# Differential attention in a hybrid encoder layer: a dense half group between scores and transposes, and the product two blocks on

## The chip, the cores and the metric

The kernel runs on one core of one Trainium2 chip. The metric is device time in microseconds (us) of one execution; a median over several executions is compared.

The engines are TensorE (PE; its weight loads are PEld), VectorE (DVE), ScalarE (ACT), GpSimd (POOL) and SyncE (SP, which here only issues DMAs). Each runs its own instructions in order; they wait for one another through semaphores.

## The reference, cut to what matters

One layer with 1024 tokens and 1024 channels, in float32. Only branch A, the differential attention, is touched by the change: 8 heads, each with two sets of queries and keys of width 64 and values of width 128.

```
h = layer_norm(x);  proj = h @ w_in
qa, ka, va, qb, kb, vb, ga, gb = split(proj)
# branch A, per head, 128-query blocks, chunk-causal mask, relative bias:
s = q_m . k_m * scale + bias           (m = 0, 1)
p_m = softmax(s)
attn = p_0 - lam * p_1
o = attn @ v;   o = o * rsqrt(mean(o^2) + eps) * subln_g * 0.8
# branch B: banded attention with sinks (16 heads)
merged = sigmoid(ga) * (ya @ w_branch_a) + sigmoid(gb) * (yb @ w_branch_b)
h = layer_norm(alpha * h + merged @ w_out);  squared-ReLU MLP;  layer_norm
```

## The kernel before, in words

**Precision.** Every dense product takes float32 apart into a high and a low part (tiles named `_hi` and `_lo`) and adds three matmuls: high by high, low by high, high by low (`three`, L472, recorded as L474 to L476). ACT writes a high part by a copy, DVE or POOL the low part by a subtraction.

**Dense groups.** The columns of `w_in` are cut in tiles of 128. A tile makes two groups of 24 matmuls, one for each half of the 1024 tokens, in one of two PSUM banks (`GEMM`); a half group is 12 matmuls. For each tile SP loads the weights (L336), ACT makes the high part (L725, `split_weights`) and POOL the low part (L959). A group's result is evicted by ACT (`group_hi`, L734) and, for queries and keys, also by DVE (`qk_lo`, L1065), which frees the bank.

**Branch A.** The loop runs over 8 heads h and 8 query blocks i (step n = 8 h + i). Block i sees (i + 1) tiles of 128 keys. While head h is computed, the twelve half groups that make the queries, keys and values of head h + 1 are laid between its pieces: `HALVES = [2, 1, 1, 1, 1, 2, 2, 2]` per block (counted by `at`). In head 7 they belong to tiles of branch B: one for keys, one for values, and the first halves of two for queries. The engines' queues in one block, before:

- PE: first scores of block i (`block_a(0)`, L510, up to 512 keys); transposes of block i - 1's probabilities (L498); for i >= 4 the second scores (`block_a(1)`); the half groups; the product of block i - 1 with the values (`attend_a`, L542, L543, one bank `PV`); in block 0 also the transposes of the head's values.
- DVE: adds the bias to the scores and takes the maximum (L1159, one per m and score block; L1164 joins two, L1165 negates); subtracts for the low part of block i - 1's transposes (`batch_lo`, L1060); waits for the exponentials; reciprocal and coefficient (L1173, L1174); combines both softmaxes (L1176); low parts of the half groups (L1075); adds the halves of block i - 1's product (`sum_halves`, L1137); in block 0 the low part of the values.
- ACT: evicts block i - 1's transposes (`batch_hi`, L731); two exponentials (L826); evicts the half groups; scales and squares the rows of block i - 1's product (`out_rows`, L806, L809), whose store it issues; in block 0 the values; after blocks 1, 4 and 6 the next tile's weights (L725).

Score blocks use three PSUM banks in turn (`SC`): a pair of scores waits for `scores_read >= units[1] - 2`, so that the bank of its second unit has been read by L1159 (L505). Transposes use two banks (`TR`), each reused once its low part has been taken (L496). A product waits until DVE has added the halves of the one before (`pv_read`).

**Storage.** `res` holds the normalised input until SP has stored it (`h_spill`, L393); branch B writes there later, and ACT waits for these stores (`spilled`, L849) between the branches. `pT` holds the transposed probabilities, high and low, once.

Of the kernel before, what the change touches and what calls it, by code (L numbers as in the profile page):

```python
# [8 lines left out]
F32R = mybir.dt.float32r  # L9
# [68 lines left out]
for _h in range(A_HEADS):  # L78
    for _i in range(NT):
        if _i == 0:  # L80
            if _h > 0:
                BATCHES += [("pa", _h - 1, NT - 1, b) for b in range(2)]
            BATCHES += [("va", _h, b) for b in range(2)]
        else:
            BATCHES += [("pa", _h, _i - 1, b) for b in range(1 + (_i - 1) // 4)]
BATCHES += [("pa", A_HEADS - 1, NT - 1, b) for b in range(2)]
# [15 lines left out]
def program(nc, x, ln_in_g, ln_in_b, rel_bias, w_in, lambda_q1, lambda_k1, lambda_q2, lambda_k2, subln_g, sinks,  # L102
# [6 lines left out]
    with ExitStack() as ctx:  # L109
# [10 lines left out]
        aux = [nc.alloc_sbuf_tensor_at(f"aux{i}", [P, 2, SEQ], F32, offset=y_at + (i * KT + 6) * SEQ * 4) for i in range(2)]  # L120
        hT = [sb("hT_hi", [P, KT, SEQ], F32R), sb("hT_lo", [P, KT, SEQ], F32R)]
        res = sb("res", [P, NT, DM])
        mix = sb("mix", [P, 4, SEQ])
# [15 lines left out]
        v_side = [t[:, 7, :].rearrange("p (t c) -> p t c", t=NT) for t in y]  # L139
        pT = [y[1][:, 4 + r, :].rearrange("p (t q) -> p t q", q=P) for r in range(2)]  # L140
        pT_b = [[t[:, slot, 0:768] for t in y] for slot in (3, 6)]
# [29 lines left out]
        sums = small[:, 54:58].rearrange("p (s m) -> p s m", s=2)  # L171
        inv = small[:, 58:62].rearrange("p (s m) -> p s m", s=2)
        coef = small[:, 62:64]
# [132 lines left out]
        def batch_views(batch, part):  # L306
# [3 lines left out]
            if kind == "pa":  # L310
                _, h, i, b = batch
                c = min(4, i + 1 - 4 * b)
                return [(pT[part][:, 4 * b:4 * b + c, :], bank[:, 0:c, :])]
            if kind == "pb":
# [156 lines left out]
        def _(pe):  # L471
# [63 lines left out]
            def attend_a(h, i):  # L535

                n = h * NT + i
                pe.wait_ge(tr_lo, BATCH[("pa", h, i, i // 4)] + 1)
                if n:
                    pe.wait_ge(pv_read, n)  # L540
                for t in range(i + 1):
                    pe.matmul(PV[:, 0:2 * P], pT[0][:, t, :], v_a[:, t, :, :], start=t == 0, stop=False)  # L542
                    mm = pe.matmul(PV[:, 0:P], pT[1][:, t, :], v_a[:, t, 0, :], start=False, stop=t == i)  # L543
                mm.then_inc(pv_done, 1)

            for h in range(A_HEADS):
                at = 0
                for i in range(NT):
                    if i == 0:
                        pe.wait_ge(freed_dve, freed(False, LAST[TILE[("ka", h)]]))  # L550
                    def block_a(c):
                        scores([SCORE[("a", h, i, m, c)] for m in range(2)], h % 2,
                               [([t[:, h % 2, i * P:(i + 1) * P] for t in q], slice(c * HALF, min((c + 1) * HALF, (i + 1) * P)), 0)])

                    block_a(0)
# [159 lines left out]
        def _(act):  # L715
# [84 lines left out]
            def out_rows(n, h, i):  # L800

                act.wait_ge(pv_read, n + 1)
                act.wait_ge(inv_ready, n + 1)
                if n >= 4:
                    act.wait_ge(o_stored[n % 4], 16 * (n // 4))
                act.activation(o_rows[:, n % 4, :], o_sum[:, n % 2, 0:P], ACT.Copy, scale=inv[:, i % 2, 0:1]).then_inc(o_scaled, 1)  # L806
                if n >= 1:
                    act.wait_ge(sq_done, n)
                act.activation(unused[:, :], o_sum[:, n % 2, 0:P], ACT.Square, scale=inv[:, i % 2, 0:1],  # L809
                               accum_out=sq_sum[:, i, h:h + 1]).then_inc(sq_done, 1)  # L810
                if n >= 1:
                    store_rows(n - 1)

            def prev_a(h, i, steps=NT):
                return (h, i - 1) if i else (h - 1, steps - 1)

            for h in range(A_HEADS):
                at = 0
                for i in range(NT):
                    prev = prev_a(h, i)  # L820
                    if prev[0] >= 0:
                        for b in range(1 + prev[1] // 4):
                            batch_hi(("pa",) + prev + (b,))
                    act.wait_ge(max_ready, h * NT + i + 1)
                    for m in range(2):
                        e = act.activation(s_a[:, i % 2, m, 0:(i + 1) * P], s_a[:, i % 2, m, 0:(i + 1) * P], ACT.Exp,  # L826
                                           bias=neg_max[:, i % 2, m:m + 1], accum_out=sums[:, i % 2, m:m + 1])
                    e.then_inc(exp_done, 1)
                    for _ in range(HALVES[i]):
# [3 lines left out]
                    if prev[0] >= 0:  # L833
                        out_rows(prev[0] * NT + prev[1], *prev)
                    if i == 0:
                        for b in range(2):
                            batch_hi(("va", h, b))
# [4 lines left out]
            out_rows(A_HEADS * NT - 1, A_HEADS - 1, NT - 1)  # L842
# [6 lines left out]
            act.wait_ge(spilled, 16 * NT)  # L849

# [197 lines left out]
        def _(dve):  # L1048
# [91 lines left out]
            for h in range(A_HEADS):  # L1140
# [4 lines left out]
                for i in range(NT):  # L1145
                    slot = i % 2
                    prev = (h, i - 1) if i else (h - 1, NT - 1)
                    chunks = 1 + i // 4
# [16 lines left out]
                    dve.tensor_scalar(neg_max[:, slot, :], mx[:, slot, :, 0], -1.0, None, ALU.mult).then_inc(max_ready, 1)  # L1165
                    if prev[0] >= 0:
                        for b in range(1 + prev[1] // 4):
                            batch_lo(("pa",) + prev + (b,))

                    dve.wait_ge(exp_done, step + 1)  # L1170
                    if step >= 2:
                        dve.wait_ge(sq_done, step - 1)
                    link(dve.reciprocal(inv[:, slot, :], sums[:, slot, :]))  # L1173
                    link(dve.scalar_tensor_tensor(coef[:, slot:slot + 1], sums[:, slot, 0:1], neg_lam, inv[:, slot, 1:2], ALU.mult, ALU.mult))  # L1174
                    p = [s_a[:, slot, m, 0:(i + 1) * P] for m in range(2)]
                    dve.scalar_tensor_tensor(p[0], p[1], coef[:, slot:slot + 1], p[0], ALU.mult, ALU.add).then_inc(probs_ready, 1)  # L1176
                    dve.sem_inc(inv_ready, 1)
                    for _ in range(HALVES[i]):
# [3 lines left out]
                    if prev[0] >= 0:  # L1182
                        sum_halves(step - 1)
                    if i == 0:
                        for b in range(2):
                            batch_lo(("va", h, b))
            for b in range(2):
                batch_lo(("pa", A_HEADS - 1, NT - 1, b))

            sum_halves(A_HEADS * NT - 1)  # L1190
            for b in range(2):
# [196 lines left out]
```

## Time and profile before

| what | value |
|---|---|
| median of 3 runs | 1929.89 us (1929.71 to 1931.53) |
| the profiled execution, its own time | 1934.76 us |
| its span, first to last instruction | 1932.9 us |
| PE matmuls | 1835.3 us, 95% of the span |
| DVE, ACT, POOL | 906.2, 609.7, 504.3 us (47%, 32%, 26%) |
| mean granted TensorE clock | 0.987 of full speed |
| DMA | 117.88 MB, mean 61 GB/s |

The profile gives one execution. A view of waits says which engine's line stood still for which other's, in total, how often, and for how long at most. A timeline lists instructions in order with start, duration, engine, line, operation and tiles. Branch A lies between about 84 and 565 us, branch B between 565 and 764 us.

### The profile page before, as it was taken

The numbers are of one execution on the slowest core, as the hardware profiler recorded it, in microseconds if no ns is written. First come the engines' busy times: TensorE is split into PE (matmuls) and PEld (weight loads), VectorE is DVE, ScalarE is ACT, GpSimd is POOL, SyncE is SP. The second block draws the span as 40 slices with busy tenths as digits, with TensorE's granted clock in tenths as the row PEclk, the third lists the DMA queues.
The fourth block names the chain that finished last, engine by engine and source line by source line (L and its number), as shares of the span: only waits on it lengthen the run. The fifth ranks groups of instructions, "written<-read, shape, count | busy, mean of one in ns | idle before, by whom it ended". The sixth has DMA issues, their size and how long they took to land.

```text
span 1932.9 us, 24565 instructions
## 1 busy us (share of the span) xinstructions
PE 1835.3 (95%) x9174; PEld 1508.9 (78%) x9174; DVE 906.2 (47%) x2051; ACT 609.7 (32%) x1336; POOL 504.3 (26%) x306
## 2 busy tenths in 40 slices
PE   3899999999989998999999999999999999999996
PEld 2777777777768887888888878788888888888884
DVE  7266666676655554111432365434343333334347
ACT  4355555555545555220222221211111111111104
POOL 5111111110113333222221210533222333333224
PEclk9999999999989998999999999999999999999998
DMA  4511111111111100124322350221111111121102
GB/s 161 199 52 32 46 34 34 44 46 33 32 38 31 31 23 23 51 70 138 120 80 66 98 196 1 76 73 48 54 43 43 43 43 43 44 72 47 43 0 87
DMA packets 143109, 117.88 MB, mean 61 GB/s; under 512 B 23285, under 2 KB 129965, under 8 KB 143021
## 3 DMA queue, kind: packets, MB, share of 16 engines
q1 hardware_dynamic: 133804, 112.51, 18.4%
q10 hardware_dynamic: 9216, 4.20, 0.8%
q8 instruction: 55, 0.90, 0.2%
q14 instruction: 34, 0.27, 0.0%
HBM read 99.87 MB, written 21.53 MB: 63 GB/s over the span
## 4 chain that ended last, share of the span: by engine, by line
PE 63%; DVE 4%; ACT 2%; issue 1%; POOL 0%; POOLq 0%; DVEq 0%
PE bank L474 20%; PE bank L475 20%; PE bank L476 20%; ACT mix L866 2%; PE bank L498 1%; DVE mix L1213 1%; PE bank L510 1%; DVE small L1218 1%; DVE res L1095 1%; DVE y_lo L1060 0%; DVE y_lo L1075 0%; ACT y_hi L744 0%; DVE res L1344 0%; ACT y_hi L731 0%; POOL res L964 0%
## 5 line engine op out<-in xcount | busy, mean ns | idle before, releaser
L474 PE MATMUL bank<-hT_hi,w_hi 128*128 128x512 f32 x1312 | 528.7, 403 | 11.6 <-ACT res L750 5.1
L475 PE MATMUL bank<-hT_lo,w_hi 128*128 128x512 f32 x1312 | 516.9, 394 | 0.0
L476 PE MATMUL bank<-hT_hi,w_lo 128*128 128x512 f32 x1312 | 516.7, 394 | 0.0
L959 POOL TENSOR_TENSOR w_lo<-w_raw,w_hi 128x1024 fp32r<-128x1024 f32 x67 | 161.6, 2411 | 710.6 <-ACT w_hi L725 710.5
L474 PEld LDWEIGHTS bank<-hT_hi,w_hi 128*128 128x128 f32 x1312 | 249.6, 190 | 71.9 <-issue 10.2
L476 PEld LDWEIGHTS bank<-hT_hi,w_lo 128*128 128x128 f32 x1312 | 249.7, 190 | 54.2
L475 PEld LDWEIGHTS bank<-hT_lo,w_hi 128*128 128x128 f32 x1312 | 250.0, 191 | 48.8
L474 PE MATMUL bank<-y_hi 128*128 128x512 f32 (+1 forms) x604 | 228.6, 378 | 3.2 <-DVE small L1344 2.6
L475 PE MATMUL bank<-y_lo,y_hi 128*128 128x512 f32 (+1 forms) x604 | 225.8, 374 | 0.0
L476 PE MATMUL bank<-y_hi,y_lo 128*128 128x512 f32 (+1 forms) x604 | 225.8, 374 | 0.0
L1327 DVE TENSOR_TENSOR res<-res,bank 128x512 f32<-128x512 f32 x224 | 154.0, 688 | 141.2 <-PE bank L476 141.2
L1313 DVE TENSOR_SCALAR mix<-bank 128x512 f32<-128x512 f32 x64 | 44.2, 691 | 256.6 <-PE bank L476 256.6
L1027 POOL TENSOR_TENSOR y_lo<-mix,y_hi 128x2048 fp32r<-128x2048 f32 x16 | 74.2, 4636 | 253.1 <-ACT y_hi L934 253.1
L474 PEld LDWEIGHTS bank<-y_hi 128*128 128x128 f32 x604 | 113.9, 189 | 24.6 <-DVE small L1344 3.8
L938 ACT ACTIVATE y_hi<-mix 128x512 fp32r<-128x512 f32 x64 | 40.5, 632 | 285.4 <-DVE mix L1315 285.4
L476 PEld LDWEIGHTS bank<-y_hi,y_lo 128*128 128x128 f32 x604 | 113.9, 189 | 20.1
L475 PEld LDWEIGHTS bank<-y_lo,y_hi 128*128 128x128 f32 x604 | 113.9, 189 | 20.0
L1031 POOL TENSOR_TENSOR y_lo<-mix,y_hi 128x512 fp32r<-128x512 f32 x64 | 83.1, 1299 | 167.8 <-ACT y_hi L938 167.8
L826 ACT ACTIVATE mix<-mix,small 128x256 f32<-128x256 f32 (+7 forms) x128 | 98.2, 769 | 62.9 <-DVE small L1165 62.9
L934 ACT ACTIVATE y_hi<-mix 128x2048 fp32r<-128x2048 f32 x16 | 30.7, 1917 | 264.8 <-PE bank L476 263.1
L1159 DVE CUSTOM_DVE_ANT_0 mix<-bank,aux 128x512 f32<-128x512 f32 (+2 forms) x192 | 99.1, 553 | 28.7 <-PE bank L510 26.8
L475 PE MATMUL bank<-y_lo,w_hi 128*128 128x512 f32 x256 | 99.6, 389 | 0.0
(132 smaller groups left out, 2634.5 us busy)
## 6 DMA issues: line engine op xcount, KB each, us to landing
w_raw<-in_w_in_dram SPq DMA_DIRECT2D x100, 256.0 KB, 3.3
w_raw<-in_w_ff_dram SPq DMA_DIRECT2D x64, 256.0 KB, 3.0
mix<-in_w_ff_dram SPq DMA_DIRECT2D x16, 1024.0 KB, 7.2
bias_rows<-bias_line SPq DMA_DIRECT2D x3, 1536.0 KB
res<-in_x_dram SPq DMA_DIRECT2D x8, 512.0 KB, 8.0
h_spill<-res SPq DMA_DIRECT2D x8, 512.0 KB, 6.7
o_spill<-o_buf ACTq DMA_DIRECT2D x64, 64.0 KB, 1.6
w_raw<-in_w_branch_b_dram SPq DMA_DIRECT2D x16, 256.0 KB, 3.9
```

The lines of the kernel that those rows point to most:

```text
L474: pe.matmul(bank, lhs[0], rhs[0], start=start, stop=False)
L475: pe.matmul(bank, lhs[0], rhs[1], start=False, stop=False)
L476: return pe.matmul(bank, lhs[1], rhs[0], start=False, stop=stop)
L826: e = act.activation(s_a[:, i % 2, m, 0:(i + 1) * P], s_a[:, i % 2, m, 0:(i + 1) * P], ACT.Exp, bias=neg_max[:, i % 2, m:m + 1], accum_out ...
L866: e = act.activation(s_b[:, slot, c, first:193], s_b[:, slot, c, first:193], ACT.Exp, bias=neg_max4[:, slot, c:c + 1], accum_out=sums4[:, ...
L938: act.activation(u[0][:, slot, n, cols], u_full[:, n, cols], ACT.Copy).then_inc(u_hi, 1)
L959: pool.tensor_tensor(w[1][:, n % 2], w_raw[:, :, :], w[0][:, n % 2].bitcast(F32), ALU.subtract).then_inc(w_lo_done, 1)
L1027: pool.tensor_tensor(w2[1][:, slot], w2_raw, w2[0][:, slot].bitcast(F32), ALU.subtract).then_inc(w2_lo, 1)
L1031: pool.tensor_tensor(u[1][:, slot, n, cols], u_full[:, n, cols], u[0][:, slot, n, cols].bitcast(F32), ALU.subtract).then_inc(u_lo, 1)
L1159: dve.tensor_tensor_reduce(out=s_a[:, slot, m, lo:hi], in0=SC[n % 3][:, 0:hi - lo], in1=bias_a[:, h % 2, off + lo:off + hi], scale=1.0, sc ...
L1313: dve.tensor_scalar(u_full[:, n, cols], GEMM[half][:, :], 0.0, None, ALU.max).then_inc(freed_dve, 1)
L1327: ins = dve.tensor_tensor(res[:, t, cols], res[:, t, cols], RING[g % 4][:, :], ALU.add)
```

## The change

Per block, PE now takes: first scores; the first half group; for i >= 4 the second scores; transposes of block i - 1; the product of block i - 2; in block 1 the transposes of the head's values; and then, where a block has two, the second half group. ACT and DVE are ordered to match: up to block 3 ACT takes the exponentials ahead of the block's first half group and the transposes, from block 4 on behind them; DVE's part from `batch_lo` to `sum_halves` stands behind the first half group's low part and ahead of the second's. Transposed probabilities get a second pair of buffers (`p_more`, laid over the first two token tiles of `res`), so ACT's wait for `spilled` moves ahead of branch A. Reciprocals get four slots instead of two. The last two products follow the loop.

```diff
@@ BATCHES (order of the transposes)
+        if _i > 0:
+            BATCHES += [("pa", _h, _i - 1, b) for b in range(1 + (_i - 1) // 4)]
+        elif _h > 0:
+            BATCHES += [("pa", _h - 1, NT - 1, b) for b in range(2)]
+        if _i == 1:
             BATCHES += [("va", _h, b) for b in range(2)]
...
+        p_more = nc.alloc_sbuf_tensor_at("p_more", [P, 2, SEQ], F32R, offset=y_at + 4 * KT * SEQ * 4)
...
-        pT = [y[1][:, 4 + r, :].rearrange("p (t q) -> p t q", q=P) for r in range(2)]
+        pT = [[t.rearrange("p (t q) -> p t q", q=P) for t in (s[:, r, :] for r in range(2))] for s in (y[1][:, 4:6, :], p_more)]
...
-        inv = small[:, 58:62].rearrange("p (s m) -> p s m", s=2)
+        inv = small[:, 136:144].rearrange("p (s m) -> p s m", s=4)
...
@@ block.tensor
-                pe.wait_ge(tr_lo, BATCH[("pa", h, i, i // 4)] + 1)
+                pe.wait_ge(tr_lo, max(BATCH[("pa", h, i, i // 4)], BATCH[("va", h, 1)]) + 1)
...
                     block_a(0)
-                    prev = (h, i - 1) if i else (h - 1, NT - 1)
-                    if prev[0] >= 0:
-                        pe.wait_ge(probs_ready, prev[0] * NT + prev[1] + 1)
-                        for b in range(1 + prev[1] // 4):
-                            transposes(("pa",) + prev + (b,))
-                    if i >= 4:
-                        block_a(1)
-                    for _ in range(HALVES[i]):
+                    step = h * NT + i
+                    for piece in range(HALVES[i]):
                         group(*ORDER[6 * (h + 1) + at // 2], range(at % 2 * 4, at % 2 * 4 + 4))
                         at += 1
-                    if prev[0] >= 0:
-                        attend_a(*prev)
-                    if i == 0:
-                        pe.wait_ge(freed_act, freed(True, LAST[TILE[("va", h)]]))
-                        for b in range(2):
-                            transposes(("va", h, b))
+                        if piece == 0:
+                            if i >= 4:
+                                block_a(1)
+                            if step >= 1:
+                                pe.wait_ge(probs_ready, step)
+                                for b in range(1 + (step - 1) % NT // 4):
+                                    transposes(("pa", (step - 1) // NT, (step - 1) % NT, b))
+                            if step >= 2:
+                                attend_a((step - 2) // NT, (step - 2) % NT)
+                            if i == 1:
+                                pe.wait_ge(freed_act, freed(True, LAST[TILE[("va", h)]]))
+                                for b in range(2):
+                                    transposes(("va", h, b))
...
-            attend_a(A_HEADS - 1, NT - 1)
+            for i in (NT - 2, NT - 1):
+                attend_a(A_HEADS - 1, i)
@@ block.scalar
+            act.wait_ge(spilled, 16 * NT)
             for h in range(A_HEADS):
                 at = 0
                 for i in range(NT):
+                    step = h * NT + i
+                    if i < 4:
+                        exp_a(h, i)
+                    for piece in range(HALVES[i]):
                         if at % 2:
                             group_hi(*ORDER[6 * (h + 1) + at // 2])
                         at += 1
+                        if piece == 0:
+                            if step >= 1:
+                                for b in range(1 + (step - 1) % NT // 4):
+                                    batch_hi(("pa", (step - 1) // NT, (step - 1) % NT, b))
+                            if i >= 4:
+                                exp_a(h, i)
+                            if step >= 2:
+                                out_rows(step - 2, (step - 2) // NT, (step - 2) % NT)
+                            if i == 1:
+                                for b in range(2):
+                                    batch_hi(("va", h, b))
                     if i in (1, 4, 6):
                         split_weights(3 * (h + 1) + (1, 4, 6).index(i) + 1)
...
@@ block.vector, behind the maximum of block i
+                    for piece in range(HALVES[i]):
                         if at % 2 and TILES[ORDER[6 * (h + 1) + at // 2][0]][0] not in FREED_BY_ACT:
                             qk_lo(*ORDER[6 * (h + 1) + at // 2])
                         at += 1
+                        if piece:
+                            continue
+                        if step >= 1:
+                            for b in range(1 + (step - 1) % NT // 4):
+                                batch_lo(("pa", (step - 1) // NT, (step - 1) % NT, b))
+                        dve.wait_ge(exp_done, step + 1)
+                        if step >= 4:
+                            dve.wait_ge(sq_done, step - 3)
...
+                        dve.scalar_tensor_tensor(p[0], p[1], coef[:, slot:slot + 1], p[0], ALU.mult, ALU.add).then_inc(probs_ready, 1)
+                        dve.sem_inc(inv_ready, 1)
+                        if step >= 2:
+                            sum_halves(step - 2)
+                        if i == 1:
+                            for b in range(2):
+                                batch_lo(("va", h, b))
...
```

## Rows read from the trace of the kernel before

**Rows 1.** Waits of PE in branch A: total us, times, longest us.

```profile
PE bank L498 <- DVE y_hi L1060: 9.0, 8, 1.2
PE bank L498 <- DVE mix L1176: 5.1, 16, 0.3
PE bank L510 <- DVE small L1159: 4.4, 16, 0.3
PE bank L542 <- DVE y_lo L1060: 2.2, 1, 2.2
PE bank L474 <- POOL w_lo L959: 2.1, 2, 1.9
```

**Rows 2.** PE's timeline in head 3: start us, us, engine line, op, tiles, [idle before].

```profile
268.15 0.39 PE L510 MATMUL bank<-y_hi 64*128 64x256 f32 x2
...
269.97 0.30 PE L498 MATMUL bank<-ident,mix 128*128 128x128 f32 x1 [1.20 <-DVE y_hi L1060]
...
273.17 0.44 PE L510 MATMUL bank<-y_hi 64*128 64x384 f32 x2
...
274.08 0.48 PE L474 MATMUL bank<-hT_hi,w_hi 128*128 128x512 f32 x1
...
276.92 0.28 PE L542 MATMUL bank<-y_hi,y_lo 128*128 128x256 f32 x1
...
300.21 0.44 PE L510 MATMUL bank<-y_hi 64*128 64x384 f32 x2
...
329.40 0.30 PE L498 MATMUL bank<-ident,mix 128*128 128x128 f32 x1 [1.20 <-DVE y_hi L1060]
```

**Rows 3.** DVE's timeline in head 3, and one row of head 7.

```profile
270.33 0.41 DVE L1159 CUSTOM_DVE_ANT_0 mix<-bank,aux 128x256 f32<-128x256 f32 x1
...
274.10 0.56 DVE L1159 CUSTOM_DVE_ANT_0 mix<-bank,aux 128x384 f32<-128x384 f32 x1 [0.36 <-PE bank L510]
...
275.18 0.17 DVE L1165 TENSOR_SCALAR small<-small 128x2 f32<-128x2 f32 x1
275.81 0.42 DVE L1060 TENSOR_TENSOR y_lo<-bank,y_lo 128x256 fp32r<-128x256 f32 x1 [0.46 <-ACT y_lo L731]
...
277.21 0.79 DVE L1174 SCALAR_TENSOR_TENSOR small<-small 128x1 f32<-128x1 f32 x1
...
279.50 0.68 DVE L1159 CUSTOM_DVE_ANT_0 mix<-bank,aux 128x512 f32<-128x512 f32 x1
...
290.27 0.68 DVE L1159 CUSTOM_DVE_ANT_0 mix<-bank,aux 128x512 f32<-128x512 f32 x1
...
292.48 2.14 DVE L1164 TENSOR_TENSOR small<-small 128x2 f32<-128x2 f32 x1
...
299.46 0.69 DVE L1159 CUSTOM_DVE_ANT_0 mix<-bank,aux 128x512 f32<-128x512 f32 x1 [0.21 <-PE bank L510]
...
550.56 1.75 DVE L1165 TENSOR_SCALAR small<-small 128x2 f32<-128x2 f32 x1
```

**Rows 4.** ACT's timeline ahead of branch A (first row) and in head 3.

```profile
80.06 1.06 ACT L725 ACTIVATE w_hi<-w_raw 128x1024 fp32r<-128x1024 f32 x1 [8.99 <-DMA w_raw<-in_w_in_dram]
...
268.52 1.06 ACT L731 ACTIVATE y_hi<-bank 128x512 fp32r<-128x512 f32 x2
...
275.68 0.60 ACT L826 ACTIVATE mix<-mix,small 128x384 f32<-128x384 f32 x1
...
277.12 0.60 ACT L742 ACTIVATE y_hi<-bank 128x512 fp32r<-128x512 f32 x1
```

**Rows 5.** POOL's timeline in head 3.

```profile
275.59 2.38 POOL L959 TENSOR_TENSOR w_lo<-w_raw,w_hi 128x1024 fp32r<-128x1024 f32 x1 [19.98 <-ACT w_hi L725]
292.21 2.40 POOL L959 TENSOR_TENSOR w_lo<-w_raw,w_hi 128x1024 fp32r<-128x1024 f32 x1 [14.23 <-ACT w_hi L725]
```

**Rows 6.** Busy time by stretch: window, length, engines (instructions), PEclk, DMA share, GB/s.

```profile
551.40:554.80 3.40, 3.40 (x10) 2.62 (x9) 0.96 (x4) 2.37 (x4) 0.89 (x1) 0.50 0.73 154
264.00:324.00 60.00, 57.51 (x336) 46.40 (x335) 39.23 (x111) 31.12 (x79) 8.00 (x4) 1.00 0.13 38
```

More of the change, by code:

```diff
@@ L79 @@
     for _i in range(NT):
-        if _i == 0:
-            if _h > 0:
-                BATCHES += [("pa", _h - 1, NT - 1, b) for b in range(2)]
+        if _i > 0:
[3 more added lines that the diff above has]
+        if _i == 1:
             BATCHES += [("va", _h, b) for b in range(2)]
-        else:
-            BATCHES += [("pa", _h, _i - 1, b) for b in range(1 + (_i - 1) // 4)]
 BATCHES += [("pa", A_HEADS - 1, NT - 1, b) for b in range(2)]
@@ L312, in batch_views @@
                 c = min(4, i + 1 - 4 * b)
-                return [(pT[part][:, 4 * b:4 * b + c, :], bank[:, 0:c, :])]
+                return [(pT[i % 2][part][:, 4 * b:4 * b + c, :], bank[:, 0:c, :])]
             if kind == "pb":
@@ L541, in attend_a @@
                 for t in range(i + 1):
-                    pe.matmul(PV[:, 0:2 * P], pT[0][:, t, :], v_a[:, t, :, :], start=t == 0, stop=False)
-                    mm = pe.matmul(PV[:, 0:P], pT[1][:, t, :], v_a[:, t, 0, :], start=False, stop=t == i)
+                    pe.matmul(PV[:, 0:2 * P], pT[i % 2][0][:, t, :], v_a[:, t, :, :], start=t == 0, stop=False)
+                    mm = pe.matmul(PV[:, 0:P], pT[i % 2][1][:, t, :], v_a[:, t, 0, :], start=False, stop=t == i)
                 mm.then_inc(pv_done, 1)
@@ L805, in out_rows @@
                     act.wait_ge(o_stored[n % 4], 16 * (n // 4))
-                act.activation(o_rows[:, n % 4, :], o_sum[:, n % 2, 0:P], ACT.Copy, scale=inv[:, i % 2, 0:1]).then_inc(o_scaled, 1)
+                act.activation(o_rows[:, n % 4, :], o_sum[:, n % 2, 0:P], ACT.Copy, scale=inv[:, i % 4, 0:1]).then_inc(o_scaled, 1)
                 if n >= 1:
                     act.wait_ge(sq_done, n)
-                act.activation(unused[:, :], o_sum[:, n % 2, 0:P], ACT.Square, scale=inv[:, i % 2, 0:1],
+                act.activation(unused[:, :], o_sum[:, n % 2, 0:P], ACT.Square, scale=inv[:, i % 4, 0:1],
                                accum_out=sq_sum[:, i, h:h + 1]).then_inc(sq_done, 1)
@@ L812, in out_rows, with exp_a @@
                     store_rows(n - 1)
-            def prev_a(h, i, steps=NT):
-                return (h, i - 1) if i else (h - 1, steps - 1)
+            def exp_a(h, i):
+                act.wait_ge(max_ready, h * NT + i + 1)
+                for m in range(2):
+                    e = act.activation(s_a[:, i % 2, m, 0:(i + 1) * P], s_a[:, i % 2, m, 0:(i + 1) * P], ACT.Exp,
+                                       bias=neg_max[:, i % 2, m:m + 1], accum_out=sums[:, i % 2, m:m + 1])
+                e.then_inc(exp_done, 1)
+            act.wait_ge(spilled, 16 * NT)
             for h in range(A_HEADS):
@@ L819, in _ @@
                 for i in range(NT):
[L820 to L829, printed above, removed]
+                    step = h * NT + i
+                    if i < 4:
+                        exp_a(h, i)
+                    for piece in range(HALVES[i]):
                         if at % 2:
@@ L832, in _ @@
                         at += 1
[L833 to L837, printed above, removed]
+                        if piece == 0:
[9 more added lines that the diff above has]
+                                    batch_hi(("va", h, b))
                     if i in (1, 4, 6):
@@ L841, in _ @@
                 batch_hi(("pa", A_HEADS - 1, NT - 1, b))
-            out_rows(A_HEADS * NT - 1, A_HEADS - 1, NT - 1)
+            for i in (NT - 2, NT - 1):
+                out_rows((A_HEADS - 1) * NT + i, A_HEADS - 1, i)
             store_rows(A_HEADS * NT - 1)
@@ L847, in _ @@
                 batch_hi(("vb", 0, b))
-            act.wait_ge(spilled, 16 * NT)
             def o_rows_b(s):
@@ L1165, in _ @@
                     dve.tensor_scalar(neg_max[:, slot, :], mx[:, slot, :, 0], -1.0, None, ALU.mult).then_inc(max_ready, 1)
[L1166 to L1178, printed above, removed]
+                    for piece in range(HALVES[i]):
                         if at % 2 and TILES[ORDER[6 * (h + 1) + at // 2][0]][0] not in FREED_BY_ACT:
@@ L1181, in _ @@
                         at += 1
[L1182 to L1186, printed above, removed]
+                        if piece:
[6 more added lines that the diff above has]
+                            dve.wait_ge(sq_done, step - 3)
+                        link(dve.reciprocal(inv[:, i % 4, :], sums[:, slot, :]))
+                        link(dve.scalar_tensor_tensor(coef[:, slot:slot + 1], sums[:, slot, 0:1], neg_lam, inv[:, i % 4, 1:2], ALU.mult, ALU.mult))
+                        p = [s_a[:, slot, m, 0:(i + 1) * P] for m in range(2)]
+                        dve.scalar_tensor_tensor(p[0], p[1], coef[:, slot:slot + 1], p[0], ALU.mult, ALU.add).then_inc(probs_ready, 1)
[5 more added lines that the diff above has]
+                                batch_lo(("va", h, b))
             for b in range(2):
                 batch_lo(("pa", A_HEADS - 1, NT - 1, b))
-            sum_halves(A_HEADS * NT - 1)
+            for n in (2, 1):
+                sum_halves(A_HEADS * NT - n)
             for b in range(2):
```

1 line of the change is left out of this document (removed).

## The prediction, made before the changed kernel was run

> **What bounds the kernel now.** I read the page's busy shares first (PE hardly rests, so only its waits can be won), then PE's waits in branch A, then one head engine by engine. The waits add up to 9.0 + 5.1 + 4.4 + 2.2 + 2.1 = 22.8 us [rows 1]: once per head, 1.2 us, the first transpose of probabilities stands behind DVE's eviction of the turned values; sixteen times, 0.3 us, transposes stand behind the probabilities (L1176); sixteen times, 0.3 us, a second score block stands behind DVE's reading of the first; in the last head 1.9 us go to a weight split and 2.2 us to the last eviction. A head repeats every 329.40 - 269.97 = 59.43 us [rows 2]; PE's own work in it is about 56.6.
>
> These waits are short because PE runs just behind a ring: DVE adds the bias and takes the maximum (L1159, L1165), ACT the exponential (L826), DVE combines (L1176), adds the product's halves (L1137) and only then reads the next block's scores. The starts of L1159 in blocks 2, 3, 5 and 6 show its turns: 274.10, 279.50, 290.27, 299.46 [rows 3]. In blocks 2 to 4, with one half group each, ring and PE are about equally long. So two things count: how much later PE now needs its results, and what the change does to the ring's own length.
>
> **What the change gives.** The matmuls stay, their order moves. Between a block's first scores and the transposes of the block before now lies a half group, 276.92 - 274.08 = 2.84 us [rows 2]: that is the new slack, once per head. The product two blocks on finds its eviction done, and values turned in block 1 end the 1.2 us wait. If the ring kept its length, nearly all of the 22.8 us would go.
>
> **What it costs the ring.** I walk the new queues through a middle head.
>
> *Entry.* Product, value transposes, scores, L1159: this order now stands before block 2 as it stood before block 1. There L1159 began 270.33 - 268.15 = 2.18 us after the scores did [rows 2, 3]; I keep it.
>
> *Block 2*, before: 279.50 - 274.10 = 5.40. ACT's two value evictions start at 268.52, last 1.06 and end 0.75 before L1159 [rows 3, 4]. In the new order the weights' split follows at once, 1.06 on ACT [rows 4], then POOL's 2.38 [rows 5]: counted from L1159's start POOL works from about 0.3 to 2.7. The maximum is due at 275.18 - 274.10 = 1.08 [rows 3], inside that stretch. L1165 alone takes 0.17 [rows 3]; no row shows it beside a split. Bounds: no hold, or a hold until POOL ends, which makes it 1.45 later (2.70 for 1.25). The nearest rows say hold: L1164, as small, took 2.14 just behind a split's start (292.48 against 292.21, in block 5 of every head); L1174 took 0.79 and ended with POOL; L1165 took 1.75 the one time it started while POOL worked, on memsets [rows 3, 5]. I take the upper end, +1.45. The old holds go: L1174's, about 0.57, and the exponential's wait behind ACT's split, about 0.33 (275.68 against 275.35 [rows 3, 4]). New in series behind the exponential are ACT's eviction of the half group, 0.60 [rows 4], and DVE's subtraction for the transposes, 0.42 less overlap, 0.34 [rows 3], less a hand-over of 0.1; DVE's low part of the half group was in the turn before and stays. 5.40 + 1.45 - 0.57 - 0.33 + 0.60 + 0.34 - 0.1 = 6.8.
>
> *Blocks 3 and 4*, before: 290.27 - 279.50 = 10.77 [rows 3]. Up to block 3 ACT now takes the exponential first and evicts transposes after it, so this eviction and DVE's subtraction no longer hide beside it: for three tiles about 0.45 (four take 0.53 [rows 4]) and 0.55 (two take 0.42), less 0.12: +0.88. In block 4 DVE's low part of the half group moves beside the exponential, about -0.6; the exponential stands some 0.2 behind the late transposes. Sum 11.25.
>
> *Block 5*, before: 299.46 - 290.27 = 9.19 with L1164's 2.14, which stays: the split again follows L1137 and the row output. That output takes 292.21 - 290.27 - 1.06 = 0.88 with its hand-overs [rows 3 to 5], so 0.7 alone. DVE's low part of K now waits for DVE's halves, then ACT's row output 0.7, then its eviction 0.60, with 0.06 of hand-overs; before, eviction and output ran beside L1176. The 0.21 that L1159 waited for PE goes. 9.19 + 1.36 - 0.21 = 10.34.
>
> *Close.* The second scores of block 6 need the bank that DVE reads first, 0.74 after L1159 starts (0.68 [rows 3] and 0.06). From there to the scores of the next block 2 PE did 273.17 + 59.43 - 300.21 = 32.39 us [rows 2]; in the new order a half group and a small product leave this stretch (2.84 + 0.25), two pieces of block 5 come in (0.66 + 1.12), and waits go (1.26 + 0.06): 29.8.
>
> Period: 2.18 + 6.8 + 11.25 + 10.34 + 0.74 + 29.8 = 61.1 us, 1.7 more than 59.43. PE would wait in block 3 for the probabilities of block 2 (about 1 us), and in blocks 4, 5 and 6 for a score bank (1.6, 0.4, 1.6): 4.6 us in place of 2.8. Behind a PE that waits for a bank stand its transposes and the product; DVE has other work meanwhile.
>
> *Ends.* From head 0's block 2 to head 7's it is seven periods, 7 x 1.7 = +11.9. Head 0 starts without old products: about 1.1 us sooner at block 2 and 0.6 in the entry, -1.7. In head 7 the split for the second Q tile is queued on ACT behind rows that now wait for L1176 of block 6, and PE needs it sooner: by the same walk a wait of 5.0 for the 1.9 of rows 1, +3.1. The last 2.2 goes, but the two last products share one bank and wait for DVE between them, and the last transposes wait: +0.4. Sum: 11.9 - 1.7 + 3.5 = **+13.7 us**.
>
> *Edits at no cost.* ACT waits for the residual's stores ahead of branch A: SP issued them before weights whose landing ACT awaits anyway until 80.06 [rows 4]; were a store later, branch A would start later by as much. Four slots of reciprocals only loosen a wait. No DMA is added; row stores come a block later on ACT's queue, and SP's loads follow the same events.
>
> The Trainium skill's page "SBUF — State Buffer", section "Who interferes with whom", says that VectorE and GpSimd share one port pair as an exclusive lock: a VectorE instruction with two inputs in SBUF, or a tensor_scalar in its two-port mode, stands still until a reading GpSimd instruction ends. L1164 agrees. By that rule L1165 is held and the period is 61.1; without it, 59.6.
>
> The profiled execution took 1934.76 us, 0.25% above the median of 1929.89; its sum is 1948.5, and against the median I forecast **1943 us**, +0.7%.
>
> **Rivals.**
> (a) *The maximum isn't held.* Block 2 takes 5.35, the period is 59.6, about as before, and the ends remain, +2 to +3: 1932, no change. Against it stand the rows named; for it, that no row shows just this pair.
> (b) *Faster: PE leads.* The longer ring stays inside the slack; the 22.8 us go, head 7's split costs 3: 1910. It decides at the second scores of block 4: if DVE has read that block's first scores before PE has done its half group, PE never stops. My walk has DVE 1.6 us late there. For it: 2.84 us of slack per head equal today's waits.
> (c) *Slower still: the clock.* After the 1.9 us wait in head 7 PE was granted 0.50 for 3.4 us, which cost 1.7; a whole head with its 1.2 us wait kept 1.00 [rows 6]. Waits of 1.6 lie between. If the one in block 6 brings such a stretch each time, 7 x 1.7 = +12: 1955. The Trainium skill's page "TensorE: Matmul & The Clock Gate", section "HAM oscillation — how this bites in real kernels", describes this: an engine idling between bursts falls back to the lower of its two clocks.
> (d) *It does nothing:* waits only move, the ring's turns stay as they are: 1930.
>
> **How the numbers follow.** Forecast 0.40, (a) 0.13, (b) 0.22, (c) 0.20, (d) 0.05. 0.2%, 3.9 us, is about what a measurement can tell here. Slower: forecast and (c), with a little of (a): 0.62; faster: (b) and a little of (a): 0.24; same 0.14. The forecast's own range is 1936 to 1950 (block 2's hold and head 7, 3 us each, and rounding over seven heads). The range reaches down into (b) and up through (c): 1911 to 1959, some 0.1 left out on either side.
>
> **What would show it.** Right: the 1.2 us wait of the first transpose is gone; L1165 takes 1.5 us or more in block 2 of each head; scores wait for L1159 in blocks 4 and 6 by over 1 us; a head repeats at 61 us; head 7 waits some 5 us for the split. Wrong: a head at 57 to 58 us with waits under 0.5, or L1165 at 0.17 throughout. A granted clock below 1.00 in heads 1 to 6 would be (c).

## The result, and the profile after

| | kernel before | changed kernel |
|---|---|---|
| median, same chip | 1930.71 us (1929.71 to 1931.65) | 1951.94 us (1949.07 to 1956.15, 4 runs) |
| ratio to before | | 1.0109, 95% interval 1.0088 to 1.0129 |
| the profiled execution (its span) | 1934.76 us (1932.9) | 1950.15 us (1948.4) |
| mean granted clock in it | 0.987 | 0.987 |

The change costs 21 us between medians and 15.5 us between the spans of the two profiled executions; the forecast was +13.7, made against the profiled execution, and 1943 us for the median. In the changed kernel line numbers are higher: L1165 is the bias and maximum (before L1159), L1170 and L1171 join and negate the maxima, L1188 combines the softmaxes, L1082 is the low part of a half group, L966 POOL's weight split, L499 the transposes, L511 the scores, L543 and L544 the product.

PE's waits in branch A (total us, times, longest us) answer to [rows 1]:

```profile
PE bank L511 <- DVE small L1165: 21.5, 15, 1.5
PE bank L499 <- DVE mix L1188: 7.9, 8, 2.4
PE bank L475 <- POOL w_lo L966: 4.8, 1, 4.8
PE bank L499 <- DVE y_lo L1067: 0.3, 1, 0.3
```

22.8 us of waits became 34.5 (one more, of 0.6, lies behind this view at 582.88). The turned values no longer hold the probabilities' transposes, which was 9.0; the 0.3 that is left stands ahead of the values' own transposes, once, in head 0. In their place scores wait for a bank that DVE has not read, twice a head, and transposes wait once a head for the probabilities.

PE's timeline: two rows ahead of branch A and its start, head 3 with the start of head 4's block 2, head 7's block 2 and the end of branch A; columns as in [rows 2].

```profile
49.91 1.16 PE L499 MATMUL bank<-ident,res 128*128 128x128 f32 x8 [1.07 <-DVE hT_lo L1067]
...
54.68 0.80 PE L475 MATMUL bank<-hT_hi,w_hi 128*128 128x512 f32 x1 [1.48 <-DVE hT_lo L1067]
...
83.67 0.33 PE L511 MATMUL bank<-y_hi 64*128 64x128 f32 x2
...
94.81 0.45 PE L511 MATMUL bank<-y_hi 64*128 64x384 f32 x2
...
278.44 0.44 PE L511 MATMUL bank<-y_hi 64*128 64x384 f32 x2
...
287.23 0.55 PE L499 MATMUL bank<-ident,mix 128*128 128x128 f32 x3 [0.78 <-DVE mix L1188]
...
293.55 0.33 PE L511 MATMUL bank<-y_hi 64*128 64x128 f32 x2 [1.41 <-DVE small L1165]
...
309.62 0.44 PE L511 MATMUL bank<-y_hi 64*128 64x384 f32 x2 [1.47 <-DVE small L1165]
...
312.16 0.45 PE L475 MATMUL bank<-hT_hi,w_hi 128*128 128x512 f32 x1
...
314.74 0.39 PE L477 MATMUL bank<-hT_hi,w_lo 128*128 128x512 f32 x1
315.06 0.50 PE L511 MATMUL bank<-y_hi 64*128 64x512 f32 x2
...
339.88 0.44 PE L511 MATMUL bank<-y_hi 64*128 64x384 f32 x2
...
524.23 0.44 PE L511 MATMUL bank<-y_hi 64*128 64x384 f32 x2
...
565.03 0.79 PE L475 MATMUL bank<-hT_hi,w_hi 128*128 128x512 f32 x1 [4.77 <-POOL w_lo L966]
...
570.30 0.50 PE L511 MATMUL bank<-y_hi 64*128 64x512 f32 x2
...
578.78 1.09 PE L499 MATMUL bank<-ident,mix 128*128 128x128 f32 x8 [2.44 <-DVE mix L1188]
...
587.70 0.33 PE L511 MATMUL bank<-y_hi 64*128 64x128 f32 x2
```

A head repeats every 339.88 - 278.44 = 61.44 us (before 59.43). It contains the wait in block 3 for the probabilities of block 2, and those in blocks 4 and 6 for a bank. Ends of matmuls are modelled, so a bracket is somewhat less than the time lost. Where nothing waits, the last matmul of a half group starts 0.23 us ahead of transposes and 0.32 ahead of scores (314.74 to 315.06). Start to start, less that, the three cost 0.94, 1.48 and 1.54, and a fourth in block 5 costs 0.22. (The expectations below take off 0.23 ahead of scores too, and so have 1.57 and 1.63.)

DVE's timeline in head 4, blocks 2 to 6, and after it the one POOL row that falls beside block 2:

```profile
342.07 0.55 DVE L1165 CUSTOM_DVE_ANT_0 mix<-bank,aux 128x384 f32<-128x384 f32 x1
...
343.14 1.62 DVE L1171 TENSOR_SCALAR small<-small 128x2 f32<-128x2 f32 x1
...
348.87 0.68 DVE L1165 CUSTOM_DVE_ANT_0 mix<-bank,aux 128x512 f32<-128x512 f32 x1
...
350.20 0.17 DVE L1171 TENSOR_SCALAR small<-small 128x2 f32<-128x2 f32 x1
...
360.01 0.68 DVE L1165 CUSTOM_DVE_ANT_0 mix<-bank,aux 128x512 f32<-128x512 f32 x1
...
362.22 2.14 DVE L1170 TENSOR_TENSOR small<-small 128x2 f32<-128x2 f32 x1
...
369.72 0.69 DVE L1082 SCALAR_TENSOR_TENSOR y_lo<-bank,y_hi 128x512 fp32r<-128x512 f32 x1 [1.33 <-ACT y_hi L749]
370.33 0.68 DVE L1165 CUSTOM_DVE_ANT_0 mix<-bank,aux 128x512 f32<-128x512 f32 x1
```

```profile
342.34 2.38 POOL L966 TENSOR_TENSOR w_lo<-w_raw,w_hi 128x1024 fp32r<-128x1024 f32 x1 [18.21 <-ACT w_hi L728]
```

The maximum of block 2 (L1171) takes 1.62 us and ends at 344.76, with POOL's split (344.72); one block later the same instruction takes 0.17. In block 5 the low part of the half group (L1082) is the last thing ahead of block 6's scores, after 1.33 us idle for ACT.

Busy time by stretch, columns as in [rows 6]:

```profile
54.00:58.50 4.50, 3.82 (x10) 3.06 (x11) 2.46 (x12) 1.82 (x3) 0.00 (x0) 0.62 0.53 201
84.00:520.00 436.00, 409.89 (x2349) 318.03 (x2348) 277.38 (x789) 219.23 (x556) 55.91 (x29) 1.00 0.13 38
563.00:570.00 7.00, 4.97 (x12) 3.79 (x12) 0.55 (x2) 0.00 (x0) 1.98 (x1) 0.52 0.36 77
580.00:587.50 7.50, 6.89 (x37) 6.73 (x36) 2.74 (x5) 2.59 (x8) 0.92 (x2) 0.54 0.06 17
590.00:750.00 160.00, 149.53 (x1033) 126.85 (x1033) 88.50 (x357) 93.84 (x323) 61.71 (x85) 0.99 0.13 31
```

Through seven heads the granted clock stays at 1.00, the upper of its two levels (2.4 GHz). At the end of branch A it falls to the lower one (1.2 GHz) twice, behind the waits of 4.77 and 2.44 us.

### The profile page after: what moved, and what is told of

It is laid out like the page before. It is cut to its first block, busy times and chain, and to the rows that moved or that the text cites. A ratio compares the mean times of both kernels' runs of the same rounds, so it can differ in the third digit from the quotient of the medians.

```text
span 1948.4 us, 24564 instructions
## 1 busy us (share of the span) xinstructions
PE 1839.3 (94%) x9174; PEld 1500.2 (77%) x9174; DVE 907.3 (47%) x2051; ACT 609.7 (31%) x1336; POOL 504.2 (26%) x306
## 4 chain that ended last, share of the span: by engine, by line
PE 77%; DVE 12%; ACT 6%; issue 4%; POOL 0%; DMA 0%; SPq 0%; POOLq 0%; DVEq 0%; ACTq 0%
PE bank L475 23%; PE bank L476 23%; PE bank L477 23%; PE bank L511 3%; PE bank L499 3%; ACT mix L820 2%; DVE mix L1165 2%; PE bank L543 2%; ACT mix L873 2%; DVE res L1102 1%; DVE mix L1222 1%; DVE small L1171 1%; DVE o_buf L1144 1%; DVE small L1170 1%; DVE small L1227 1%
## 5 line engine op out<-in xcount | busy, mean ns | idle before, releaser
L966 POOL TENSOR_TENSOR w_lo<-w_raw,w_hi 128x1024 fp32r<-128x1024 f32 x67 | 161.4, 2409 | 714.1 <-ACT w_hi L728 714.1
L1165 DVE CUSTOM_DVE_ANT_0 mix<-bank,aux 128x512 f32<-128x512 f32 (+2 forms) x192 | 98.9, 552 | 39.4 <-PE bank L511 37.4
L820 ACT ACTIVATE mix<-mix,small 128x256 f32<-128x256 f32 (+7 forms) x128 | 98.2, 769 | 57.0 <-DVE small L1171 56.9
L477 PE MATMUL bank<-y_hi,w_lo 128*128 128x512 f32 x256 | 99.6, 389 | 0.0
```

What stands on the lines that cost most here:

```text
L477: return pe.matmul(bank, lhs[1], rhs[0], start=False, stop=stop)
L966: pool.tensor_tensor(w[1][:, n % 2], w_raw[:, :, :], w[0][:, n % 2].bitcast(F32), ALU.subtract).then_inc(w_lo_done, 1)
L1165: dve.tensor_tensor_reduce(out=s_a[:, slot, m, lo:hi], in0=SC[n % 3][:, 0:hi - lo], in1=bias_a[:, h % 2, off + lo:off + hi], scale=1.0, sc ...
```

## The experiments

All but the last start from the changed kernel. "Head" is the distance between the block-2 scores of neighbouring heads (61.45 in the changed kernel). Ratios are to the kernel before on the same chip.

**1. The first split out of the maximum's way.** In each head the first weights are split behind block 0's exponentials instead of behind block 1.

```diff
+                    if i == 0:
+                        split_weights(3 * (h + 1) + 1)
-                    if i in (1, 4, 6):
+                    if i in (4, 6):
```

> The changed kernel with one step moved: in each head the weights that ACT split behind the values of block 1 are split behind the exponentials of block 0, so that POOL's 2.4 us no longer lie beside the maximum of block 2. Ring theory (the DVE and ACT turns from block 2 to block 6 set a head's length, so any shortening of a turn shortens the head): L1165 in block 2 falls from 1.62 to 0.17, the head from 61.45 to 60.0 us, and the run by about 7 x 1.45 = 10 us against the changed kernel's 1951.9, to 1942. Rival (the waits of PE are separate, and the hold of L1165 counts only in the one wait behind it, for the probabilities of block 2): that wait of 0.94 goes and the others stay, head 60.5, run 1945. Rival (the hold of the maximum is hidden): head 61.4, run 1952.

Measured: 1938.68 us (10 runs), ratio 1.0032 (1.0019 to 1.0045); head 60.00. Block 2's maximum, on DVE's timeline of this kernel:

```profile
276.68 0.17 DVE L1173 TENSOR_SCALAR small<-small 128x2 f32<-128x2 f32 x1
```

The head loses 1.45 us, which is 1.62 less 0.17, and the wait in block 3 is gone. So it was this hold that made block 2's turn long, and PE paid for all of it. ACT's half of the split can't have been it: in the changed kernel ACT was done with it 0.9 us before the maximum was due. The run came out 3 us under the 1942 expected. The heads made 10.2 us of the 15.0 between the two profiled executions; 4.2 lie in the stretch from head 7's block 2 to branch B, where the lower clock held for 6.8 us instead of 13.7.

**2. The half group's eviction off block 2's turn.** In block 2 ACT takes `group_hi` behind `batch_hi`, DVE `qk_lo` behind the combination.

```diff
-                        if at % 2:
+                        if at % 2 and i != 2:
...
+                            if i == 2:
+                                group_hi(*ORDER[6 * (h + 1) + 1])
```

> The changed kernel with block 2 alone put back into the older order: ACT evicts the transposes before the half group, DVE takes the half group's low part behind the combined probabilities. The probabilities of block 2 come about 0.8 us sooner, but the turn of the ring stays, since the low part still stands in it (about 0.2 to 0.3 shorter). Ring theory: PE's wait of 0.94 for the probabilities of block 2 nearly goes, to 0.1 or 0.2, and comes back as a longer wait for the score bank in block 4 (1.57 to about 2.2); head 61.2, run 1950. Rival (each wait of PE is a price of its own): the 0.94 is won, head 60.6, run 1945.

Measured: 1952.93 us (4 runs), ratio 1.0114 (1.0088 to 1.0141); head 61.24. The period came out as the walk along the ring had it, 0.2 less, too little to show in the time. Where PE waits I had wrong: the wait of block 3's transposes shrank from 0.94 to 0.13, and 0.60 of it came back one step behind, at the product, which waits until DVE has added the halves of the one before:

```profile
PE bank L543 <- DVE o_buf L1146: 2.9, 6, 0.5
```

**3. Block 5 in the order of before.** In block 5 ACT evicts the half group ahead of the row output, DVE takes its low part ahead of `sum_halves`.

```diff
-                            if step >= 2:
+                            if step >= 2 and i != 5:
                                 out_rows(step - 2, (step - 2) // NT, (step - 2) % NT)
...
+                    if i == 5:
+                        out_rows(step - 2, h, 3)
```

> The changed kernel with block 5 alone reordered: ACT evicts the half group of the keys before it writes the output rows, DVE takes its low part before it adds the product's halves, as before the change. Ring theory: block 5's turn falls from 10.3 to about 9.0, PE's wait for the bank in block 6 from 1.63 to 0.3, the head from 61.45 to 60.15, the run by about 9 us to 1943; head 7, where no low part stands there, is unchanged. Rival (block 6's wait comes from the maximum held by POOL in block 5, 2.13 us, and not from the order behind it): wait and head stay, run 1952.

Measured: 1944.71 us (4 runs), ratio 1.007 (1.0045 to 1.0095); head 60.03, the wait in block 6 is 0.1 instead of 1.54. One of the seven heads was longer, 61.24. PE's timeline shows the wait of block 4 in it, and the windows the stretches around (as above):

```profile
469.41 0.33 PE L511 MATMUL bank<-y_hi 64*128 64x128 f32 x2 [1.42 <-DVE small L1167]
```

```profile
404.00:466.00 62.00, 59.63 (x344) 46.14 (x343) 39.99 (x114) 32.48 (x84) 8.00 (x4) 1.00 0.13 38
470.50:474.50 4.00, 4.00 (x17) 2.85 (x16) 3.13 (x10) 2.21 (x5) 0.00 (x0) 0.57 0.00 0
```

The head before has the same wait and keeps 1.00. Head 7, behind the seven, has it too, and the clock falls there again (0.52 from 532.5 to 536 us). So what rival (c) feared happens, but in two heads of eight here, and behind no such wait in the changed kernel's profiled execution.

**4. Head 7's split ahead of its need.** In head 7 the second Q tile's weights are split behind block 5.

```diff
+                    if i == 5 and h == A_HEADS - 1:
+                        split_weights(TILE[("qb", 1)])
```

> The changed kernel with one step moved in head 7 alone: the weights of the second query tile are split on ACT behind block 5 instead of block 6. My account of the ends (the split is queued behind rows that wait for the probabilities of block 6): PE's wait of 4.8 us for POOL falls to under 0.5, the half-clock stretch behind it goes too or moves, and the start of branch B comes 5 to 8 us sooner; the run falls by 4 to 8 us, to 1944 to 1948, with heads 0 to 6 as they are. Rival (the end of head 7 is set by DVE and ACT anyway): the wait moves to the last transposes, run 1951.

Measured: 1945.12 us (4 runs), ratio 1.0069 (1.0045 to 1.0092); heads unchanged, 61.45. The wait of 4.8 is gone, and with it the low clock behind it and the one at the end:

```profile
553.00:580.00 27.00, 22.83 (x152) 18.48 (x152) 16.39 (x39) 13.69 (x33) 5.53 (x7) 1.00 0.13 31
```

PE's timeline shows the waits that are left there:

```profile
565.02 0.50 PE L511 MATMUL bank<-y_hi 64*128 64x512 f32 x2 [1.31 <-DVE small L1167]
...
572.60 1.09 PE L499 MATMUL bank<-ident,mix 128*128 128x128 f32 x8 [1.54 <-DVE mix L1190]
...
576.58 0.36 PE L543 MATMUL bank<-y_hi,p_more 128*128 128x256 f32 x1 [1.31 <-DVE o_buf L1146]
```

Branch B starts at 579.43 instead of 587.70. From head 7's block 2 to it are 54.73 us instead of 63.47, 8.7 less. PE's waits in it fell by 3.7 only: 4.77, 2.44 and 0.61 became 1.31, 1.54 and 1.31. The clock's share of the end of branch A is thus about 5 us. It is no fixed price: kernels 1, 2 and 5 keep the wait of 4.8, and in their traces the lower clock holds in this stretch for 6.8, 3.4 and 6.8 us.

**5. Block 3's exponentials behind the transposes' eviction**, as from block 4 on.

```diff
-                    if i < 4:
+                    if i < 3:
...
-                            if i >= 4:
+                            if i >= 3:
```

> The changed kernel with block 3 alone changed: ACT evicts the transposes ahead of the exponentials there, as from block 4 on, so that DVE's subtraction lies beside them again. Ring theory: block 3's turn gets shorter by 0.85, PE's wait for the bank in block 4 falls from 1.57 to about 0.7, the head from 61.45 to 60.6 us, the run by about 6 to 1946. Rival (exponentials first is the better order, since the transposes come late and now hold ACT up): head 61.5 or longer.

Measured: 1943.95 us (4 runs), ratio 1.0072 (1.0045 to 1.0098); head 60.61. Block 3's eviction hides beside DVE's maximum again; the wait in block 4 falls from 1.48 to 0.65.

**6. All five edits together.**

> The five edits together: the early split, block 2's and block 5's order, block 3's exponentials, head 7's split. Ring theory: the shortenings add, 1.45 + 0.2 + 1.4 + 0.85 = 3.9 us, and PE's waits of 4.45 us in a head leave room for all of it: head 57.5 us, 1.9 below the kernel before; with head 7's 7 us the run falls from 1951.9 to about 1918, 12 below the kernel before. Rival (the shortenings overlap, the ring has another bound near 59.5): head 59 to 60, run 1930 to 1935.

Measured: 1914.77 us (6 runs), ratio 0.9916 (0.9898 to 0.9934): faster than both kernels. The four edits that touch the ring took 1.45, 0.21, 1.42 and 0.84 off the head; together that makes 61.45 - 3.92 = 57.53, and the head measures 57.51. Nothing else moved in. PE's waits from 80 to 520 us, all that the view lists:

```profile
PE bank L499 <- DVE y_lo L1075: 0.3, 1, 0.3
```

Shorter stops than the view lists remain, 0.1 to 0.2 us in blocks 4, 5 and 6.

**7. The sixth edit: block 5's hold too.** The value weights are split right behind block 4's exponentials, so that the joining of the maxima in block 5 is not held.

```diff
+                            if i == 4:
+                                split_weights(3 * (h + 1) + 2)
```

> The same five edits, and the value weights split right behind block 4's exponentials, so that POOL is not at work when block 5 joins its two maxima (L1164 of the kernel before, 2.1 us beside the split). Ring theory: that instruction falls to 0.16 and block 5's turn gets up to 2 us shorter, more than the rest of PE's waits; PE leads, head 56.6 to 56.9 us, run about 1912. Rival (the hold only moves to the combination of block 4's probabilities, which then waits for POOL): head 57.5 as with the five edits.

Measured: 1915.65 us (6 runs), ratio 0.9919 (0.9899 to 0.9939); head 57.40. The hold is gone, first kernel 6, then this one, on DVE's timeline of block 5:

```profile
287.08 2.13 DVE L1178 TENSOR_TENSOR small<-small 128x2 f32<-128x2 f32 x1
```

```profile
286.24 0.16 DVE L1180 TENSOR_TENSOR small<-small 128x2 f32<-128x2 f32 x1
```

2.0 us off the ring gave PE 0.11 per head, and nothing in the time. I had expected 56.6 to 56.9. The ring hardly binds any more: PE's stops in a head sum to 0.28 (blocks 4 and 5), so its own work is 57.40 - 0.28 = 57.1, not the 56.6 of before, and that floor was nearly reached by kernel 6.

**8. The kernel before with both splits moved**, to behind the exponentials of blocks 0 and 4: is the gain of kernel 6 the splits' alone?

```diff
+                    if i in (0, 4):
+                        split_weights(3 * (h + 1) + 1 + i // 4)
-                    if i in (1, 4, 6):
+                    if i == 6:
```

> The kernel before, with two splits moved alone: behind block 0's and block 4's exponentials instead of behind blocks 1 and 4. It asks what the moved splits give without the change's slack. The holds of block 2 (0.57 and 0.33) and block 5 (2.1) go; left are PE's waits that the old order has by itself: for the values in block 0 (1.26) and for the second scores (0.4, 0.4, 0.25). Ring theory with the old order: head 58.6 us, run about 1924, and the gap to the kernel with all six edits, some 12 us, is what the changed order is worth once the ring is short. Rival (the order is worth nothing): this kernel comes within 3 us of that one.

Measured: 1926.56 us (12 runs), ratio 0.9977 (0.9964 to 0.999); head 58.90 (expected 58.6). The waits from 80 to 520 us, but for one of 0.2:

```profile
PE bank L498 <- DVE y_hi L1062: 9.1, 8, 1.2
PE bank L510 <- DVE small L1161: 5.6, 15, 0.5
```

The 1.2 us for the turned values stays in the old order, whatever the ring does. Kernel 6 is 11.8 us faster than this one, and 7 x (58.90 - 57.51) = 9.7 of that lie in the heads: with a short ring the new order, with its repairs in blocks 2, 3 and 5, is worth that much. In the changed kernel it came with a longer ring.

## Why the prediction was right, and where its sum was not

**The mechanism.** The forecast's rows came as named: the wait for the turned values gone; waits for banks in blocks 4 and 6 (forecast 1.6 and 1.6, measured 1.48 and 1.54), for probabilities in block 3 (1 against 0.94), 0.4 against 0.22 in block 5.

**The turns of the ring.** Block 2 takes 348.87 - 342.07 = 6.80 (forecast 6.8). Blocks 3 and 4 take 360.01 - 348.87 = 11.14 (11.25), block 5 370.33 - 360.01 = 10.32 (10.34). The hold of the maximum, the only price that the trace of before did not show, was taken at its upper end and measured there: 1.62 - 0.17 = 1.45. The Trainium skill's page "SBUF — State Buffer", section "Who interferes with whom", has a VectorE instruction that needs the port pair stand still until the GpSimd instruction ends; the trace agrees, to 0.04 us. One of the rows that spoke for the hold was read too widely: L1165 of the kernel before started twice while POOL worked, not once. At 550.56 it took 1.75, beside memsets that [rows 5] does not show; at 84.19 it took 0.19 and ended with a copy of POOL's (84.36), so that start does not speak against it.

**Close: the step that was 0.46 short.** From block 6's second scores to the next block 2 I had 29.8 for PE alone; it is 339.88 - 309.62 = 30.26. I moved pieces at the durations they had had, but a half group costs by what stands around it. In block 6 before, two stood in one piece and took 306.51 - 300.94 = 5.57, or 2.79 each (rows below); divided by scores, the one behind block 6's product takes 315.06 - 312.16 = 2.90. The six half groups of this stretch take 0.7 us more in all, its transposes 0.3 less, the rest nearly the same. This is how PE's own work per head became 57.1 instead of 56.6 (kernel 7); the forecast's sum had left it unchanged. The cause is read from these rows; no run divides the half groups alone.

**The account**, profiled execution against profiled execution. What isn't in the rows above stands here, PE's timeline of the kernel before:

```profile
49.06 1.16 PE L498 MATMUL bank<-ident,res 128*128 128x128 f32 x8 [1.07 <-DVE hT_lo L1060]
...
53.82 0.50 PE L474 MATMUL bank<-hT_hi,w_hi 128*128 128x512 f32 x1 [1.47 <-DVE hT_lo L1060]
...
82.93 0.33 PE L510 MATMUL bank<-y_hi 64*128 64x128 f32 x2
...
94.72 0.44 PE L510 MATMUL bank<-y_hi 64*128 64x384 f32 x2
...
300.94 0.50 PE L474 MATMUL bank<-hT_hi,w_hi 128*128 128x512 f32 x1
...
306.51 0.28 PE L542 MATMUL bank<-y_hi,y_lo 128*128 128x256 f32 x1
...
511.11 0.44 PE L510 MATMUL bank<-y_hi 64*128 64x384 f32 x2
...
565.49 0.33 PE L510 MATMUL bank<-y_hi 64*128 64x128 f32 x2
```

| stretch | before | after | difference | forecast |
|---|---|---|---|---|
| to the first scores of branch A | 82.93 | 83.67 | +0.74 | 0 |
| to head 0's block 2 | 11.79 | 11.14 | -0.65 | -1.1 |
| seven periods to head 7's block 2 | 416.39 | 429.42 | +13.03 | +11.3 |
| to the start of branch B | 54.38 | 63.47 | +9.09 | +3.5 |
| the rest | 1367.41 | 1360.70 | -6.71 | 0 |
| sum | 1932.9 | 1948.4 | +15.5 | +13.7 |

(The forecast's 11.3 is 11.9 less the 0.6 of head 0's entry; the first period was in fact 60.72, 0.73 short.) So the sum is near, but by luck: the ends were 5.6 dearer than forecast, and the rest, which I had at nothing, gave back 6.7.

**Ends: the term that was mis-sized.** The split's wait itself came as forecast, 4.8 for 5.0, or +2.9 against before. I left out two things. Head 7 has its own waits in blocks 3 to 5, in brackets 0.78, 1.41 and 0.15, 2.3 us where before had 1.2; counting periods up to its block 2 left them outside, +1.1. And the clock: the half group behind the 4.77 us ran at the lower level, 570.30 - 565.03 = 5.27 us instead of 2.9, and the last products and transposes again, some 3 us more; before lost 1.7 there [rows 6], so +3.6. I had counted the clock as a rival in the heads and not as a price of the wait that I forecast myself. Its size is not fixed: it differs from trace to trace (experiment 4). The last waits, 2.4 and 0.6 us in place of 2.2, are +0.8 where I had +0.4. That makes 8.4 of the 9.1; PE's dearer work in this head, some 0.5, is most of what is left.

**The rest** is the same code, and before lost more there by the clock: 0.96 in 160 us of branch B against 0.99 in the changed kernel (rows above and here).

```profile
53.40:57.40 4.00, 3.58 (x16) 2.97 (x17) 2.21 (x11) 1.58 (x3) 0.00 (x0) 1.00 0.53 202
580.00:740.00 160.00, 152.09 (x1021) 128.68 (x1018) 84.96 (x341) 90.65 (x313) 63.60 (x87) 0.96 0.12 29
```

Over the whole rest the lower level was granted for 46.9 us before and for 33.4 in the changed kernel, and half of the difference is 6.7. Kernel 8, with branch A in the old order, has it for 33.5 us, 0.99 in the same 160 us of branch B, and takes 1361.03 for the rest; the nine traces other than that of before have 1360.6 to 1365.3. So this is where the low clock fell in that execution, by chance, and not a gain of the change. Executions of the kernel before, beside kernels 5 to 8, run from 1923.26 us at a mean clock of 0.993 to 1937.67 at 0.986. The profiled one stands 4.0 us above its median and that of the changed kernel 1.8 below its own: that is why the medians differ by 21 and the profiled executions by 15.5. Without the 6.7 the account comes to 22, which is what the medians say, and the forecast of 13.7 was about 8 short. The median of 1951.94 lies above the forecast's own range (1936 to 1950) and inside the wider one (to 1959).

**The rivals.** (a), the maximum not held: refuted by L1171's rows. Experiment 1 shows what (a) describes: a head of 60.0 where (a) had 59.6, and 1938.68 us where it had 1932, the heads (0.4 each) and the ends being dearer than (a) counted. (b), PE leads: in the changed kernel DVE is late at the very place I had named, the second scores of block 4; in kernel 6 it is not, and there the rival's time of 1910 is nearly reached (1914.77). (c), the clock in the heads: 1.00 from 84 to 520 us in the profiled execution, lower in two heads of eight in experiment 3; what it does to other executions is open. The Trainium skill's page "TensorE: Matmul & The Clock Gate", section "HAM oscillation — how this bites in real kernels", has an engine that idles between bursts fall to its lower clock. Here that is so behind the waits of 4.77 and 2.44 us, while the fourteen waits of about 1.5 us between 84 and 520 us passed without it. (d), nothing happens: refuted by the ratio.

**Edits at no cost.** ACT's earlier wait for the residual's stores cost nothing that I can find: the 0.7 us at branch A's start are there well ahead of it, 0.20 at the first dense matmul (40.29 against 40.09) and 0.85 at 49.91 against 49.06; in between the clock rose to its upper level at 44.4 us instead of 42.8. The low clock behind 54.68 (0.62 in 54.0 to 58.5) adds nothing in the end: before, PE waits 1.35 us for DVE at 71.79, and in the changed kernel it does not. Experiment 1, which keeps that wait of ACT's, starts branch A at 82.81.

## What to carry to other kernels

When PE runs just behind a ring through other engines, a reordering that gives PE slack is paid for by each piece that it puts in series on that ring: walk the ring instruction by instruction, and the price per piece can be had to 0.1 us, and undone piece by piece (here four edits of 1.45, 1.42, 0.84 and 0.21 us added up to 3.92). Look where a long instruction of another engine will lie beside a tiny one on the ring's path: the same negation of two columns took 0.17 or 1.62 us. Where a forecast makes a wait of several microseconds on PE, price the low clock behind it too, as a range (in the end of branch A it held for 3.4 to 13.7 us where PE waited 4.8).

## What the hardware showed that was not expected

- **The same waits, another clock.** Ahead of branch A, PE has the same waits in both kernels, 1.07 and 1.47 or 1.48 us among them, and the same work around them. Before kept 1.00 behind them; in the changed kernel the granted clock was 0.62 in the 4.5 us behind. Seven of the ten traces have such a stretch there; before, experiment 1 and experiment 8 have none. What decides it the rows don't show.
- **A wait costs more than itself.** Taking away a wait of 4.8 us, 3.7 of waiting in all, moved the start of branch B by 8.3 us (experiment 4).
- **PE's work has a price by order.** The same matmuls took PE about 0.5 us per head more in the new order: half groups in one piece of two took 2.79 us each, divided 2.90.
